# A three-layer block kernel: parameter loading, modulation and turning put into one block, the post-norm gate into the projection

**Profile.** The page is one execution under the profiler, slowest core; times in us unless marked ns, Lnnn a source line. Parts: engine busy times, 40 slices in busy tenths (PEclk is TensorE's granted clock), DMA queues, the critical chain, the costliest instruction groups (busy, mean ns, idle before and its releaser), DMA issues. The chain is left out here.

```text
span 2174.8 us, 25376 instructions
## 1 busy us (share of the span) xinstructions
PE 1737.1 (80%) x11090; PEld 1036.1 (48%) x11090; DVE 402.9 (19%) x706; ACT 292.4 (13%) x479; POOL 26.1 (1%) x42
## 2 busy tenths in 40 slices
PE   3999999999999999989899796565565566666565
PEld 1866875788588747878687441111111111111111
DVE  0224522242200001545442310000000000000001
ACT  1140303233100002230230110000000000000001
POOL 0000000000000000000100000000000000000000
PEclk9999999999999999999999798878778888887888
DMA  9242261343464323310526399999999999999997
GB/s 342 104 155 79 78 232 70 103 169 130 146 233 147 126 87 105 127 43 9 158 96 242 116 421 428 428 429 428 429 429 429 429 428 429 428 429 429 429 429 319
DMA packets 119720, 558.07 MB, mean 257 GB/s; under 512 B 15512, under 2 KB 50270, under 8 KB 94942
## 3 DMA queue, kind: packets, MB, share of 16 engines
q1 hardware_dynamic: 115509, 545.61, 62.8%
q10 hardware_dynamic: 4136, 11.36, 1.4%
HBM read 555.90 MB, written 1.05 MB: 256 GB/s over the span
## 5 line engine op out<-in xcount | busy, mean ns | idle before, releaser
L3321 PE MATMUL ps<-ring,xn 128*32 128x512 f32 x2048 | 318.4, 753 | 217.4 <-DMA ring<-in_w_exp_up 113.9
L3321 PEld LDWEIGHTS ps<-ring,xn 128*32 128x32 f32 x2048 | 61.5, 124 | 461.5 <-DMA ring<-in_w_exp_up 184.6
L3341 PE MATMUL ps<-ring,hT 128*32 128x512 f32 x1024 | 173.0, 810 | 102.8 <-DMA ring<-in_w_exp_down 95.3
L483 PE MATMUL ps<-hT,ring 128*128 128x256 f32 x1072 | 237.8, 384 | 2.0 <-PEq L2171 1.1
L483 PEld LDWEIGHTS ps<-hT,ring 128*128 128x128 f32 x1072 | 206.2, 193 | 32.5 <-issue 3.9
L1011 PE MATMUL ps<-hT,ring 128*128 128x256 f32 x768 | 179.0, 383 | 0.0
L2099 PE MATMUL ps<-hT,ring 128*128 128x256 f32 x704 | 155.1, 384 | 1.8 <-PEq L854 1.8
L1011 PEld LDWEIGHTS ps<-hT,ring 128*128 128x128 f32 x768 | 141.2, 190 | 19.8 <-issue 1.7
L2099 PEld LDWEIGHTS ps<-hT,ring 128*128 128x128 f32 x704 | 135.7, 193 | 21.2 <-issue 2.2
L3341 PEld LDWEIGHTS ps<-ring,hT 128*32 128x32 f32 x1024 | 32.3, 130 | 224.8 <-DMA ring<-in_w_exp_down 161.5
L3419 DVE TENSOR_TENSOR hT<-hT,ps 128x512 f32<-128x512 f32 x16 | 11.0, 688 | 572.8 <-PE ps L3321 567.7
(11 more groups left out here) (535 smaller groups left out, 1408.3 us busy)
## 6 DMA issues: line engine op xcount, KB each, us to landing
ring<-in_w_exp_up SPq DMA_DIRECT2D x64, 2048.0 KB, 26.6
ring<-in_w_exp_gate SPq DMA_DIRECT2D x64, 2048.0 KB, 25.7
ring<-in_w_exp_down SPq DMA_DIRECT2D x64, 2048.0 KB, 25.8
ring<-in_w_in SPq DMA_DIRECT2D x28, 2048.0 KB, 7.9
ring<-in_w_ffn_in SPq DMA_DIRECT2D x11, 2048.0 KB, 8.8
ring<-in_w_ada SPq DMA_DIRECT2D x6, 2048.0 KB, 15.5
ring<-in_w_in SPq DMA_DIRECT2D x6, 1536.0 KB, 6.7
ring<-in_w_out SPq DMA_DIRECT2D x4, 2048.0 KB, 12.4
```

Of the source, the lines that this page charges most:

```text
L483: last = nc.tensor.matmul(k.ps[:, 2 * slot + n // 2, (n % 2) * S:(n % 2 + 1) * S], wt[:, c, n * P:(n + 1) * P], src[:, c, 0:S], start=c == ...
L3321: last = nc.tensor.matmul(k.ps[32 * j:32 * j + 32, bank, :], xe[:, 2 * n + cc, :], slot(q, EFF)[:, cc, j * TILE:(j + 1) * TILE], start=n = ...
L3341: last = nc.tensor.matmul(k.ps[32 * i:32 * i + 32, Y + h, :], act_t[:, i, j, :], slot(q, D)[:, i, h * BANK:(h + 1) * BANK], start=j == 0, ...
```

**Starting point.**

| | before |
|---|---|
| median of 3 runs | 2171.81 us (2171.15 to 2173.47) |
| the profiled execution | 2176.63 us, span 2174.8 us |
| busy PE, DVE, ACT, POOL | 80%, 19%, 13%, 1% |
| HBM read | 555.90 MB, 256 GB/s over the span |
| busy share of DMA from about 1,300 us on | nine tenths and more |
| first product of the projection | 64.37 us |

**Task.**

```python
mod = silu(c) @ w_ada + b_ada                       # 3 x 1024: shift, scale, gate
h = rms_norm(x) * g_pre * (1 + scale) + shift       # the input of the first projection
qkv, b_and_a, z, ... = split(h @ w_in)              # b_and_a: the 8 "narrow" columns
...                                                 # gated delta rule, attention, merge
x = x + gate * rms_norm(merged @ w_out) * g_post
...                                                 # second layer
scores = q @ k.T + rpb[row_off, col_off]            # third layer: windowed attention,
                                                    # columns outside the window are masked
```

**Modification.** The three opening blocks become one, `head`. It loads only the early parameters (160 columns of the constants and the first group of rows), computes shift and scale from four tiles of w_ada, and transposes the normed rows between the products of the tiles. The other 22 parameter loads are issued by the sync engine at the start of the projection, and the narrow products and their copy come after the projection's first tile. The gate's two tiles of w_ada are loaded and multiplied in the projection, ahead of its third and fifth tiles, into rows that `first_merge` sums with one product. In `first_merge` the bias of the gate is loaded, spread over the partitions, and added there. The mask is added by VectorE at the start of the next block.

```diff
+def parameter_loads(k):
+    early, late = [(k.constants[:, 0:EARLY_CONSTANTS], ins["constants"][:, 0:EARLY_CONSTANTS])], []
+    for name, (g, row, n, at, m) in PARAM_ROWS.items():
...
+        (late if g else early).append((k.param_rows[row:row + n, g, at:at + m], flat.rearrange("(n m) -> n m", m=m)))
...
+    late += narrow
...
+    late.append((k.constants[:, EARLY_CONSTANTS:], ins["constants"][:, EARLY_CONSTANTS:]))
+    return early, late
+def modulation_products(k, rows, w, bank):
+    for half in range(2):
+        for j in range(4):
+            c = 4 * half + j
+            last = k.nc.tensor.matmul(k.ps[32 * j:32 * j + 32, bank, :], rows[:, c, :], w[:, c, :], start=half == 0, stop=half == 1)
+    return last
-def modulation(k, ahead):
+def head(k, x, ahead):
...
         @block.sync
         def _(sp):
+            for u in range(MOD_TILES):
+                sp.dma_start(k.slot(u, TILE), columns(k.ins["w_ada"], 0, TILE)(u)).then_inc(k.w_landed[u], 16)
             issue(k, sp, ahead)
         @block.tensor
         def _(pe):
...
+            pe.wait_ge(k.params_landed, 16 * len(early))
+            nc.tensor.transpose(k.ps[:, 6, P:2 * P], k.param_rows[:, 0, :], k.const("ident")).then_inc(k.products, 1)
+            pe.wait_ge(k.activations, CONDITION)
...
+            for u in range(MOD_TILES):
                 pe.wait_ge(k.w_landed[u], 16)
+                modulation_products(k, cw, k.slot(u, TILE), u).then_inc(k.tile_done[u], 1)
                 if u:
                     turn_rows(u - 1)
+                if u == 2:
+                    turn_x()
+            turn_rows(MOD_TILES - 1).then_inc(k.products, 1)
         @block.scalar
         def _(act):
...
+            for n, (dst, src) in enumerate(early):
+                act.dma_start(dst, src).then_inc(k.params_landed, 16)
+            act.dma_start(k.x[:, :, :], x.rearrange("b (t p) d -> p (b t) d", p=P)).then_inc(k.x_landed, 16)
...
 def project(...):
             for n, part in enumerate(stream.parts):
+                beside(n, "sync", sp)
...
             for index, part in enumerate(stream.parts):
+                if narrow and index == 1:
+                    w, out, n, landed = narrow
+                    pe.wait_ge(k.late_landed, landed)
...
                 beside(index, "tensor", pe)
 def delta_inputs(k, s, parts):
...
     def sync(sp):
+        for dst, src in late:
+            sp.dma_start(dst, src).then_inc(k.late_landed, 16)
+        sp.dma_start(*post_gate_tile(k, 0)).then_inc(post_gate_landed, 16)
         sp.dma_start(s.gain, ...).then_inc(k.loads, 16)
     def vector(dve):
         wait_copied(k, dve, q_part)
+        conv(0)
+        dve.wait_ge(k.late_landed, 16 * LATE)
+        dve.wait_ge(k.activations, a0)
         k.vchain(nc.vector.tensor_tensor(th(s.t1), k.small[:, :, 4:8], over(k.rows_bc[:, 4:8], TT), ALU.add))
...
-        conv(0)
         wait_copied(k, dve, k_part)
...
+    def second_post_gate_tile(sp):
+        sp.wait_ge(post_gate_done, 1)
+        sp.dma_start(*post_gate_tile(k, 1)).then_inc(post_gate_landed, 16)
+    between = {2: {"tensor": post_gate_products(0), "scalar": both(softplus_and_beta, post_gate_copy(0))},
                3: {"tensor": running_sums},
+               4: {"tensor": both(row_sums, post_gate_products(1)), "scalar": both(post_gate_copy(1), rows), "sync": second_post_gate_tile},
...
 def first_merge(k, m, tiles, ahead):
+            sp.dma_start(gate, k.ins["b_ada"][:, 2 * D:3 * D].partition_broadcast(P)...).then_inc(gain_landed, 16)
             sp.dma_start(gain, k.ins["g_post"].partition_broadcast(P)...).then_inc(gain_landed, 16)
...
-            pe.wait_ge(gate_ready, 1)
             for b in range(2):
-                last = nc.tensor.matmul(k.ps[:, 4 + b, :], k.const("ones"), gate_diag[:, b * BANK:(b + 1) * BANK], ...)
+                last = nc.tensor.matmul(k.ps[:, 4 + b, :], k.const("group_starts"), post_gate_rows(k)[:, b * BANK:(b + 1) * BANK], ...)
...
-            for c in range(DC):
-                last = nc.vector.tensor_scalar(gate_diag[:, c * P:(c + 1) * P], k.const("ident"), k.mod[:, 2 * DC + c:2 * DC + c + 1], None, ALU.mult)
-            last.then_inc(gate_ready, 1)
             dve.wait_ge(row_ready, 1)
-            dve.wait_ge(gain_landed, 16)
-            nc.vector.tensor_tensor(gain, gain, k.ps[:, 4:6, :]..., ALU.mult).then_inc(row_read, 1)
+            dve.wait_ge(gain_landed, 32)
+            k.vchain(nc.vector.tensor_tensor(gate, gate, k.ps[:, 4:6, :]..., ALU.add))
+            nc.vector.tensor_tensor(gain, gain, gate, ALU.mult).then_inc(row_read, 1)
 # third layer: in the block before, on GpSimd
-            pool.wait_ge(s.bias_landed, 16 * (S // GRID) ** 2)
-            for t in range(TT):
-                nc.gpsimd.tensor_tensor(tile, tile, over(k.const("mirrored_window"), NA_H * S // GRID), ALU.add).then_inc(s.bias_ready, 1)
 # at the start of VectorE's part of group_norm_and_attentions
+            dve.wait_ge(s.bias_landed, 16 * (S // GRID) ** 2)
+            for t in range(TT):
+                nc.vector.tensor_tensor(tile, tile, over(k.const("mirrored_window"), NA_H * S // GRID), ALU.add).then_inc(s.bias_ready, 1)
             dve.wait_ge(rows_summed, 1)
```

More of the change, by code:

```diff
@@ L240, in along @@
     return ap.unsqueeze(2).broadcast_to([ap.shape[0], ap.shape[1], n])
[L245 to L311, removed]
@@ L462, in _ @@
         def _(pe):
[L463 to L469, removed]
-            for index, part in enumerate(stream.parts):
+            for index, part in enumerate(stream.parts):
+                if narrow and index == 1:
+                    w, out, n, landed = narrow
+                    pe.wait_ge(k.late_landed, landed)
+                    for t in range(TT):
+                        for c in range(chunks):
+                            last = nc.tensor.matmul(k.ps[:, 4, t * n:(t + 1) * n], hT[:, c, t * P:(t + 1) * P], w[:, c, :],
+                                                    start=c == 0, stop=c == chunks - 1)
+                    last.then_inc(k.products, 1)
                 beside(index, "tensor", pe)
@@ L496, in _ @@
         def _(act):
-            if narrow:
-                w, out, n = narrow
-                act.wait_ge(k.products, p0 + 1)
-                nc.scalar.copy(out, k.ps[:, 4, 0:TT * n].rearrange("p (t n) -> p t n", n=n))
             for index, part in enumerate(stream.parts):
+                if narrow and index == 1:
+                    w, out, n, _ = narrow
+                    act.wait_ge(k.products, p0 + 1)
+                    nc.scalar.copy(out, k.ps[:, 4, 0:TT * n].rearrange("p (t n) -> p t n", n=n)).then_inc(k.activations, 1)
                 beside(index, "scalar", act)
@@ L521, in _ @@
                 gpsimd(pool)
-    k.advance(products=1 if narrow else 0)
+    k.advance(products=1 if narrow else 0, activations=1 if narrow else 0)
 def wait_copied(k, dve, part):
@@ L727, in first_merge @@
     st = MergeStats(k)
-    gate_diag, gain = k.tok[:, 1536:1536 + D], k.tok[:, 2560:2560 + D]
+    gate, gain = k.tok[:, 1536:1536 + D], k.tok[:, 2560:2560 + D]
     junk = m.branches[1]["gate"][:, :, :].rearrange("p c s -> p (c s)").rearrange("p (t n) -> p t n", t=TT)
@@ L740, in _ @@
         def _(sp):
+            sp.dma_start(gate, k.ins["b_ada"][:, 2 * D:3 * D].partition_broadcast(P).rearrange("p a n -> p (a n)")).then_inc(gain_landed, 16)
             sp.dma_start(gain, k.ins["g_post"].partition_broadcast(P).rearrange("p a n -> p (a n)")).then_inc(gain_landed, 16)
@@ L748, in _ @@
         def _(pe):
-            pe.wait_ge(gate_ready, 1)
             for b in range(2):
-                last = nc.tensor.matmul(k.ps[:, 4 + b, :], k.const("ones"), gate_diag[:, b * BANK:(b + 1) * BANK], start=True, stop=True)
+                last = nc.tensor.matmul(k.ps[:, 4 + b, :], k.const("group_starts"), post_gate_rows(k)[:, b * BANK:(b + 1) * BANK], start=True, stop=True)
             last.then_inc(row_ready, 1)
@@ L1106, in matrices, with condition, post_gate_rows, post_gate_tile @@
     return f
-def modulation(k, ahead):
-    nc = k.nc
-    p0, v0, a0 = k.starts()
-    cw = k.hT[:, 0, 0:DC * 32].rearrange("p (c n) -> p c n", n=32)
-    rstd, sums = k.stat[:, 0:TT], k.stat[:, TT:2 * TT]
-    rows = k.tok[:, 0:3 * D]
-    tiles = 3 * D // TILE
+MOD_TILES = 2 * D // TILE
+def condition(k):
+    return k.xs[:, 0, 0:DC * CAP].rearrange("p (c n) -> p c n", n=CAP)
+def post_gate_rows(k):
+    return k.xs[:, 1, :]
+def post_gate_tile(k, n):
+    return k.tok[:, 3584:3584 + SLOT].rearrange("p (c n) -> p c n", n=TILE), columns(k.ins["w_ada"], 2 * D, TILE)(n)
@@ new lines, in modulation_products @@
+def modulation_products(k, rows, w, bank):
[4 more added lines that the diff above has]
+    return last
+EARLY_CONSTANTS = P + CAP + 1
+def parameter_loads(k):
+    ins = k.ins
+    early, late = [(k.constants[:, 0:EARLY_CONSTANTS], ins["constants"][:, 0:EARLY_CONSTANTS])], []
+    for name, (g, row, n, at, m) in PARAM_ROWS.items():
```

(155 more changed lines are left out.)

14 lines of the change are left out of this document (10 added, 4 removed).

**Estimate beforehand.** It took a chain of opening blocks to bound the projection's start, and TensorE, then expert-weight transfers, later work. -25.2 + 5.1 + 3.9 + 0.3 + 1.5 + 1.5 - 2.7 = -15.6 us gave 2156 us, range 2147 to 2164 us.

**Effect.** Change in run time: -1.0%.

| | before | after |
|---|---|---|
| median | 2172.64 us (2171.15 to 2173.65, 4 runs) | 2149.31 us (2145.48 to 2157.44, 4 runs) |
| ratio, 95% interval | | 0.9895 (0.9869 to 0.9922) |
| profiled execution, its span | 2176.63 us, 2174.8 us | 2145.48 us, 2143.7 us |
| first product of the projection | 64.37 us | 35.90 us |

A forecast was written before the change was run, and what follows sets the result against it.

The forecast's parts named there:

- The start of the projection near 39 us, 25.2 us earlier: Kernel's start: one block needing some 9.5 MB replaces a chain of blocks, so the projection starts near 39 us, 25.2 us off.
- The narrow products, 5.1 us given back: In the projection: the narrow products move behind its first tile, which gives back 5.1 us of the gain.
- The gate's products, 3.9 us: In the projection: the two gate tiles, 1.93 us each, now stand there and give back 3.9 us.
- The second turning of parameters: Parameters are turned a second time, which gives back 0.3 us of the gain.
- A wait for the late loads of 1.5 us: Narrow products: late parameters, 1.9 MB and many small pieces issued only from 39 us, may make them wait 1.5 us.
- a second dip of the clock of 1.5 us: Narrow products: another dip of the granted clock, like the 0.66 around the projection's start, may cost 1.5 us.
- The merge, 2.7 us: In the merge: TensorE no longer waits 2.7 us for the diagonal, a gain of that size.
- The mask worth nothing: Bias mask: adds about 4 us to VectorE, taken to be idle or ahead of its readers there, so no effect.
- All later work shifts along: After the start: work bound by TensorE, then by expert-weight transfers that start when slots come free, all shifts along.
- The way to a slower time, TensorE waiting over 20 us for loads queued ahead of the third tile: Projection: late parameters and gate tile queue ahead, TensorE waits over 20 us in all, about 2176 us; chance of slower 0.03.

**Why the time fell, and where the prediction was right and wrong.**

The measured change is from 2172.64 to 2149.31 us, 23.3 us faster (ratio 0.9895, interval 0.9869 to 0.9922); 2156 us had been predicted, 15.6 us faster, with a range of 2147 to 2164 us. The direction and most of the mechanism were right; in four terms of the sum the gain was put too small or the cost too large, and one gain was missed outright.

The main cause is that less has to arrive ahead of the projection's first weight tile. Its first product starts at 35.90 us instead of 64.37 us. Three edits of the changed kernel show it. Putting the gate's two 2 MB tiles back in the head moved that start by 10.6 us and cost 7.6 us in all. Putting the 22 parameter loads (1.8 MB of constants and many small pieces) back there moved it by 10.3 us and cost 8.5 us. With both back it started 21.7 us later, at 57.55 us, and of the gain of 1.1% only 0.37% was left, so about two thirds of the gain is transfers moved from ahead of the projection to beside it. They are nearly free there: the narrow products waited 0.34 us for the late loads. The rest of the 28.5 us is the narrow products, which left the head (5.0 us of it), and 1.8 us that are left for the merging of the blocks. That does not price the merging by itself. In the kernel before, TensorE waited for no tile once it had begun at 35.62 us; what held it was ScalarE, which could make the condition only when the first block had ended at 33.85 us, and that block ended when the sync engine had issued everything. No run kept the three blocks apart with fewer transfers in them, so how much of the gain needs both is open.

**The start of the projection near 39 us, 25.2 us earlier.** It was 35.90 us, 28.5 us earlier. The 25.2 us is itself slightly off, as 64.37 less 39 is 25.4. The step rested on the rate of the first 20 us, 324 GB/s, which holds two slow stretches: the first 2.5 us and small loads. Tiles alone move at 387 GB/s (5.42 us each), and the last modulation tile landed at 28.34 us instead of 30. Its products took 1.92 us at the full clock; the 3 us put down for the low clock fits neither level, as 16 such products took 3.64 us before TensorE sped up. The step also left out the projection's own first weight tile, which has to arrive too: it landed at 35.31 us, and the last rows were written at 35.5 us, so both limits meet. Two more executions with the same head started the projection at 34.65 and 38.13 us, by when TensorE came to full speed, so the term is good to two or three microseconds.

**The narrow products, 5.1 us given back.** They took 3.74 us. The 5.13 us of before were taken while the granted clock was low for most of them (0.67 from 60 to 64 us in the trace before); behind the first tile they run at the full clock. The term was mis-sized by 1.4 us.

**The gate's products, 3.9 us.** Two stretches of 1.92 us, as predicted. The second turning of parameters, put at 0.3 us, took 0.27 us.

**A wait for the late loads of 1.5 us, and a second dip of the clock of 1.5 us.** The wait was 0.34 us. There was one dip to half clock at the start of the projection, 3.4 us long (0.58 from 36 to 40 us; before it was 6.8 us long), and none at the narrow products. Both costs were allowances without a row behind them.

**The merge, 2.7 us.** TensorE's wait for the diagonal fell from 2.75 to 1.03 us and the row products ran at the full clock, 1.96 us instead of 3.78, and the first branch products gained 1.3 us of clock, but a wait of 1.80 us for a weight tile appeared behind them. The net of 2.7 us agrees by luck: only 1.7 us of it is the wait that was named.

**The mask worth nothing.** This is the step that failed in kind. It was asked only whether VectorE had room for the addition, and it had: 3.43 us at the start of a block. What GpSimd's addition cost in its old place was not asked. There a VectorE product on the path of the delta rule took 3.64 us instead of 0.56 us. In the kernel before, moving the mask alone made the whole 3.6 us faster (ratio 0.9984, interval 0.9975 to 0.9993). In the changed kernel, putting it back on GpSimd held the product for 2.04 us and raised the median by 1.2 us, within the spread of the runs, so there the whole time does not show the gain and only the timeline does. The Trainium skill, "SBUF — State Buffer", section "Who interferes with whom", says that a VectorE instruction with two inputs in SBUF contends with a GpSimd instruction that reads SBUF, and that one with at most one such input, outside the two-port modes, does not. The traces agree: the product of two SBUF operands was held, and the one just before it, with one operand in PSUM, was not (0.56 us).

**All later work shifts along.** It does: in the profiled pair the lead stays at or above the 20.7 us that it has at the end of the first attention, and the expert stage begins 28.6 us earlier.

**The way to a slower time, TensorE waiting over 20 us for loads queued ahead of the third tile.** That did not come. The gate's first tile landed at 56.91 us and the third weight tile at 64.54 us, and TensorE came to them at 69.16 us.

**The sum.** With what the traces measured, the predicted terms come to 28.5 - 3.7 - 3.8 - 0.3 - 0.3 + 2.7 = 23.1 us, and the mask comes on top. The medians are 23.3 us apart and the profiled pair 31.1 us, so the account closes to a few microseconds and no better.

What stays open: the changed kernel's own times spread over 12 us (2145.48 to 2157.44) in the first comparison and over 6 us when it was run again; those of the kernel before spread over 2.5 and 7 us beside them. The clock in the head explains 2 or 3 us of it. The mean clock over the span did not order the times, and no run isolated the rest. The merge was not tried by itself, nor were the late loads at another place of the head than behind its first tile.

**What to carry to other kernels.**

List what must arrive before the first large product, add its bytes at the rate the tiles alone reach, and move everything else behind that product. In this head TensorE idled, and putting the gate's tiles there cost by their bytes and hardly by their work. Small loads issued ahead of large ones on one queue cost more here than their bytes, since the tile behind them was not issued until they were. Before work is taken off GpSimd, look at what VectorE did beside it: an operation several times its usual length in the same microseconds is part of the gain.

**What the runs showed of the hardware that had not been expected.**

- A VectorE product with two SBUF operands took 3.64 us beside a GpSimd addition that began 0.2 us earlier, 2.04 us beside one that began 1.8 us earlier, and 0.56 us without; both times it ended 0.4 us after the addition. A product with one operand in PSUM took its usual 0.56 us beside it.
- 21 loads of 64 KB and less and one of 1.8 MB, put ahead of three weight tiles, delayed the tiles by 10.2 us, with the rate down to 4 GB/s while the sync engine was issuing; as tiles, at 388 GB/s, the same bytes would take 4.7 us by estimate.
- The same head met different clocks in different executions: the 16 products of the third tile took 3.58, 1.92 and 3.64 us and the turning of x behind them 1.94, 1.95 and 3.65 us in three traces whose instructions there are the same, and the projection started at 35.90, 34.65 and 38.13 us. The printed clock alone would mislead: it says 1.00 in the first 20 us of the first trace, where a tile's products took 3.64 us.
